# All token-expert rows of a layer gathered once, in expert order, each pair taking its rows at an offset, and the scatter of a pair one pair later

## The chip, the core and the metric

One core of a Trainium2 chip runs the whole program. The metric is the time of one execution on the device in microseconds (us), the median of several runs. The engines are TensorE (PE; its weight loads are shown as PEld), VectorE (DVE), ScalarE (ACT), GpSimd (POOL) and SyncE (SP), which here only issues DMAs. SBUF is the on-chip memory, PSUM the accumulators that TensorE writes (8 banks of 128 x 512 f32).

## The reference

Two trunk layers (DEPTH 2) over 128 context and 128 latent tokens, D_MODEL 1024, all in f32. Each layer has norms, an input projection, attention and gated linear attention (GLA), an output projection, and then a grouped mixture of experts, the part that the change touches:

```python
def grouped_moe(h, router_w, router_bias, w_gate, w_up, w_down):
    hf = h.reshape(b * t, d)
    scores = jax.nn.sigmoid(jnp.matmul(hf, router_w))
    ...                                    # best group of 4 experts, top 2 inside it: top_idx, gates
    act = jax.nn.silu(jnp.einsum('nd,edf->nef', hf, w_gate)) * jnp.einsum('nd,edf->nef', hf, w_up)
    y = jnp.einsum('nef,efd->nd', act * gates[..., None].astype(act.dtype), w_down)
```

There are 16 experts with D_EXPERT 512. Each of the 256 tokens (both groups together) goes to 2 experts, so a layer has 512 token-expert rows. One expert holds 6 MB of weights (gate, up and down, 2 MB each), and a layer's experts 96 MB.

## The kernel before

Routing (L1384 to L1437). DVE turns the scores into `sel` (1 where a token goes to an expert) with a chain of some 25 small operations, TensorE counts with the matrices `before` and `ones` how many earlier tokens chose the same expert (L743 to L748), and DVE makes of it `posm`, the place of a token among the rows of each expert, and `npass`. An expert is given SLOTS = 64 rows per pass, and here one pass does it. Meanwhile TensorE turns the layer's normed activations so that tokens lie on partitions (`h2tok`, L729), and computes modulation columns of the next layer (`ada_a` L428, `ada_b` L437, on DVE `ada_bias` L1195).

Experts go in 8 pairs. For each pair (`expert_pair`, L779): DVE `onehots` (L1454, L1455) compares `posm` with 1..64 and writes two one-hot matrices, `gg` (0 or 1) and `gw` (gate weights). TensorE `gather` (L769) multiplies `h2tok` by `gg`: 16 products of 128x128 by 128x128 in two halves give the pair's 128 rows with channels on partitions, and ACT copies them to `hg`. The gate and up products (L801) read `hg` and the weights in two halves of the channels (`kh`): the first half ends with `m_rows`, the second with `m_gu`. Activations are turned (L824), the down products (L815) give `yy`, `gw` is turned (L777, `turn_gates`), and eight scatter products (L853) of `yy` with the turned gates give the pair's contribution to all 256 tokens, which DVE adds into `x` (L1480, 16 operations a pair). TensorE's order inside a pair is: gate and up, turn half 0, gather half 0 of the next pair, down half 0, turn half 1, gather half 1 of the next pair, down half 1, turn the next gates, scatter. The first pair's gather stands ahead of the loop. L853 writes two PSUM banks in turn, so its third group waits until DVE has added the first.

Weights. `ring` has 6 slots of 2 MB. A pair takes all six as units 0 to 5: gate and up of the first channel half (0 and 1, one per expert), of the second half (2 and 3), and down (4 and 5). SP loads the next unit into a slot as soon as TensorE has finished with what is in it (`expert_use`, L351): units 0 and 1 after `m_rows`, 2 and 3 after `m_gu`, 4 and 5 after each half of the down products. In addition units 0 to 2 of pair 4 have room of their own (`more`, `mixer`) and are loaded ahead of the loop (L385 to L389). Each unit is two DMAs of 1 MB. Behind the expert loads SP goes on with the next layer's `w_ada` and `w_in` into the same slots.

Layer 1 begins when all of `x` is there (`x_done`, L1498).

Of the kernel before, what the change touches and what calls it, by code (L numbers as in the profile page):

```python
# [22 lines left out]
P = 128  # L23
T = 128
# [40 lines left out]
SLOTS = 64  # L65
PAIRS = NE // 2
# [7 lines left out]
CONSTS = [("ident", P), ("ones", P), ("before", P), ("slot", SLOTS), ("cos", HD), ("sin", HD), ("order_g", NG),  # L74
# [76 lines left out]
def build(nc, xT, consts, params, lparams, w_ada, w_in, w_pa, w_pb, w_out, w_gate, w_up, w_down,  # L151
          yT, new_k, new_v, new_state):
    ctx = ExitStack()
    with ctx:
# [27 lines left out]
        npass = sb("npass", [1, LAYERS], I32)  # L182
        ps = ctx.enter_context(nc.psum_tensor("ps", [P, 8, 512], F32))
# [46 lines left out]
        gg = tmf[:, 3840:4096].rearrange("p (s n) -> p s n", s=S)  # L230
        gw = tmf[:, 4096:4352].rearrange("p (s n) -> p s n", s=S)
        h2tok = sgb[:, :, :].rearrange("p (s a) n -> p s (a n)", s=S)
# [4 lines left out]
        gates = st[:, S * NE:2 * S * NE].rearrange("p (s e) -> p s e", s=S)  # L237

# [34 lines left out]
        m_onehot, m_gather, m_hg = per_layer("m_onehot"), per_layer("m_gather"), per_layer("m_hg")  # L273
# [55 lines left out]
        def _(sp):  # L329
# [84 lines left out]
        def _(pe):  # L414
# [86 lines left out]
            for l in range(LAYERS):  # L501
# [109 lines left out]
                pe.wait_ge(in_d, 16)  # L611
# [131 lines left out]
                for s in range(S):  # L743
                    if s:
                        pe.matmul(ps[:, 1, 64 + NE:64 + 2 * NE], ones, sel[:, 0, :], start=True, stop=False)
                    pe.matmul(ps[:, 1, 64 + s * NE:64 + (s + 1) * NE], C("before"), sel[:, s, :], start=s == 0, stop=True)
                for s in range(S):
                    mm = pe.matmul(ps[:, 1, 128:128 + NE], ones, sel[:, s, :], start=s == 0, stop=s == 1)  # L748
# [10 lines left out]
                for s_ in (m_gather[l], m_gwt[l], m_rows[l], *m_gu[l], m_at[l], *m_dn[l], m_scat[l]):  # L759
                    pe.sem_inc(s_, 1)  # L760
                pe.wait_ge(ada_mod, ada_before_experts(l) + len(win))
                def gather(pss, pr, b):

                    if b == 0:
                        pe.wait_ge(m_onehot[l], pss * PAIRS + pr + 2)
# [875 lines left out]
```

## Time and profile before

| | us |
|---|---|
| median of 3 runs | 1132.73 (1131.31 to 1132.93) |
| the profiled execution | 1133.58 |
| its span in the profile | 1131.5 |
| PE busy | 1041.4 (92%) |
| PE weight loads busy | 616.4 (54%) |
| DVE, ACT, POOL busy | 354.0, 220.8, 87.1 |
| read from HBM | 309.65 MB |

The profile is one execution seen by the hardware profiler. Times inside it count from the start of the span, and the 2.1 us between the span and the execution's own time lie around it. A busy share says how long an engine had work in it, not that it worked at its peak; f32 products appear as two instructions each. "Idle before" is the time an engine stood still ahead of an instruction, followed by what released it. The DMA share is the mean busy share of the 16 DMA engines.

The layers' expert stages, from the first gate product to the last addition into `x`, run from 343.2 to 581.7 us and from 889.6 to 1128.1 us.

### The profile page before, as it was taken

How to read it: one execution, taken by the hardware profiler on the slowest of the kernel's cores; microseconds unless marked ns; L12 is line 12 of the kernel's file. 1: busy time of each engine (PE TensorE's matmuls, PEld its weight loads, DVE VectorE, ACT ScalarE, POOL GpSimd, SP SyncE). 2: the span in 40 equal slices, each digit the busy share in tenths (PEclk: the TensorE clock that was granted, in tenths of full speed). 3: DMA queues.
4: the chain of work that ended last, by engine and by line, in shares of the span. 5: the costliest groups of instructions: out<-in, count | busy, mean ns of one | idle time of the engine just before them, and what ended most of it. 6: DMA issues, size and time to landing. Idle time of an engine off the chain costs nothing.

```text
span 1131.5 us, 13591 instructions
## 1 busy us (share of the span) xinstructions
PE 1041.4 (92%) x5214; PEld 616.4 (54%) x5214; DVE 354.0 (31%) x930; ACT 220.8 (20%) x459; POOL 87.1 (8%) x52
## 2 busy tenths in 40 slices
PE   5899999978969999999989999998797899999997
PEld 2348876646835444444434687765585444444442
DVE  2124123772151222222240411168424222222222
ACT  2103223311131111111130222241103111111110
POOL 0000005620000000000000000255100000000000
PEclk9899999989989999999999999999898899999999
DMA  9985334079798999989997632242379399999994
GB/s 360 394 304 187 103 122 149 1 288 344 279 344 301 395 395 388 384 332 395 395 389 286 219 135 89 75 149 102 131 257 363 142 395 395 392 374 354 363 392 173
DMA packets 136432, 312.15 MB, mean 276 GB/s; under 512 B 4097, under 2 KB 6273, under 8 KB 136129
## 3 DMA queue, kind: packets, MB, share of 16 engines
q1 hardware_dynamic: 135808, 309.14, 73.6%
q0 software_dynamic: 576, 2.36, 0.5%
q8 instruction: 32, 0.52, 0.2%
q14 instruction: 16, 0.12, 0.0%
HBM read 309.65 MB, written 1.84 MB: 275 GB/s over the span
## 4 chain that ended last, share of the span: by engine, by line
PE 84%; DVE 9%; ACT 3%; issue 2%; DMA 2%; SPq 1%; DVEq 0%; ACTq 0%
PE ps L801 20%; PE ps L815 10%; PE ps L448 10%; PE ps L533 7%; PE ps L769 5%; PE ps L707 5%; PE ps L853 4%; PE ps L638 3%; PE ps L696 3%; PE ps L551 2%; PE ps L428 2%; PE ps L623 2%; PE ps L461 2%; DMA ring<-w_ada 2%; DVE x L1480 2%
## 5 line engine op out<-in xcount | busy, mean ns | idle before, releaser
L801 PE MATMUL ps<-ring,tmq 128*64 128x512 f32 x928 | 209.4, 594 | 0.0
L881 ACT ACTIVATE tmq<-ps 128x512 f32<-128x512 f32 (+3 forms) x152 | 74.2, 490 | 316.7 <-PE ps L533 88.6
L801 PEld LDWEIGHTS ps<-ring,tmq 128*64 128x64 f32 x928 | 67.5, 137 | 124.2 <-issue 124.2
L1480 DVE SCALAR_TENSOR_TENSOR x<-ps,mod,x 128x128 f32<-128x128 f32 x256 | 69.1, 344 | 180.5 <-PE ps L853 180.5
L815 PE MATMUL ps<-ring,tmq 128*64 128x512 f32 x512 | 116.9, 598 | 2.0 <-ACT tmq L881 2.0
L448 PE MATMUL ps<-more,ring 128*128 128x256 f32 x512 | 114.3, 381 | 0.5 <-ACT more L881 0.5
L448 PEld LDWEIGHTS ps<-more,ring 128*128 128x128 f32 x512 | 96.1, 190 | 16.8 <-issue 3.8
L533 PE MATMUL ps<-ring,more 128*128 128x512 f32 (+1 forms) x256 | 99.1, 548 | 2.9 <-DVE more L1186 2.9
L533 PEld LDWEIGHTS ps<-ring,more 128*128 128x128 f32 x256 | 48.8, 192 | 52.0 <-issue 50.4
L769 PE MATMUL ps<-tmq,sgb 128*128 128x128 f32 x512 | 65.5, 284 | 6.7 <-DVE tmq L1455 6.7
L853 PE MATMUL ps<-tmq 128*128 128x256 f32 x256 | 65.1, 393 | 5.7 <-DVE x L1480 5.7
L1469 DVE TENSOR_TENSOR tmq<-tmq,ps 128x256 f32<-128x256 f32 x32 | 13.5, 422 | 173.2 <-ACT tmq L1100 173.2
L815 PEld LDWEIGHTS ps<-ring,tmq 128*64 128x64 f32 x512 | 34.0, 136 | 61.1 <-issue 54.7
L769 PEld LDWEIGHTS ps<-tmq,sgb 128*128 128x128 f32 x512 | 62.7, 200 | 7.0 <-DVE tmq L1455 7.0
L707 PE MATMUL ps<-more,ring 128*128 128x256 f32 x256 | 57.2, 379 | 0.0
L853 PEld LDWEIGHTS ps<-tmq 128*128 128x128 f32 x256 | 44.7, 189 | 22.8 <-DVE x L1480 17.0
L428 PE MATMUL ps<-ring,cs 128*32 128x512 f32 x384 | 50.4, 647 | 4.5 <-DMA ring<-w_ada 4.5
L1100 ACT ACTIVATE tmq<-ps 128x256 f32<-128x256 f32 x32 | 12.3, 383 | 209.5 <-PE ps L801 209.5
L707 PEld LDWEIGHTS ps<-more,ring 128*128 128x128 f32 x256 | 48.6, 190 | 6.6
L1533 POOL TENSOR_TENSOR mixer<-tmq,more 128x896 f32<-128x896 f32 x16 | 44.4, 2776 | 71.3 <-ACT more L1021 71.3
L1523 POOL TENSOR_TENSOR more<-tmq,cst 128x896 f32<-128x896 f32 x16 | 33.4, 2085 | 164.6 <-PE ps L582 152.9
L638 PE MATMUL ps<-mixer 128*128 128x128 f32 x224 | 31.5, 297 | 7.2 <-DVE qin L1323 5.6
(192 smaller groups left out, 951.2 us busy)
## 6 DMA issues: line engine op xcount, KB each, us to landing
ring<-w_down SPq DMA_DIRECT2D x64, 1024.0 KB, 14.1
ring<-w_gate SPq DMA_DIRECT2D x58, 1024.0 KB, 11.2
ring<-w_up SPq DMA_DIRECT2D x58, 1024.0 KB, 13.4
ring<-w_ada SPq DMA_DIRECT2D x24, 2048.0 KB, 9.0
ring<-w_in SPq DMA_DIRECT2D x16, 2048.0 KB, 17.6
ring<-w_out SPq DMA_DIRECT2D x4, 2048.0 KB, 8.5
ring<-w_pa SPq DMA_DIRECT2D x2, 2048.0 KB, 7.8
ring<-w_pb SPq DMA_DIRECT2D x2, 2048.0 KB, 8.4
```

The source lines that it names most:

```text
L428: mm = pe.matmul(ps[j:j + 32, 7, :], cs[:, k, :], w[:, k, :], start=k < 4, stop=k >= 4)
L448: mm = pe.matmul(ps[:, 5, i * NT:(i + 1) * NT], w[:, k, m * P:(m + 1) * P], h[:, k, :], start=k == 0, stop=k == KT - 1)
L533: mm = pe.matmul(ps[:, n % 4, 0:cols], h[:, k, (n % 2) * T:(n % 2) * T + T], w[:, k, 0:cols], start=i == 0, stop=i == KT - 1)
L638: mm = pe.matmul(ps[:, 2 + v // 4, (v % 4) * T:(v % 4 + 1) * T], lhs, rhs, start=True, stop=True)
L707: mm = pe.matmul(ps[:, 4 + b % 4, (b // 4) * NT:(b // 4 + 1) * NT], w[:, k, (b % 4) * P:(b % 4 + 1) * P], sga[:, k, :], start=k == 0, stop ...
L769: mm = pe.matmul(ps[:, 4 + b, j * P:(j + 1) * P], h2tok[:, s, k * P:(k + 1) * P], gg[:, s, :], start=s == 0, stop=s == 1)
L801: mm = pe.matmul(ps[r:r + SLOTS, half, :].rearrange("p (j n) -> p j n", j=2), hg[:, k, r:r + SLOTS], gu_unit(l, kh, e, in_more)[:, :, kk, ...
L815: mm = pe.matmul(ps[r:r + SLOTS, 2 + n, :], at_[:, k, r:r + SLOTS], down_unit(l, k // 2)[:, e, k % 2, n * 512:(n + 1) * 512], start=k == 0 ...
L853: mm = pe.matmul(ps[:, 4 + f % 2, j * NT:(j + 1) * NT], yy[:, k * P:(k + 1) * P], gwt, start=True, stop=True)
L881: return act.activation(out, in_, ACT.Copy, scale=scale)
L1480: ins = dve.scalar_tensor_tensor(x[:, k, c], ps[:, 4 + f % 2, j * NT + s * T:j * NT + (s + 1) * T], mod[:, l, 40 + k, s:s + 1], x[:, k, c] ...
L1533: pool.tensor_tensor(ke, ks.unsqueeze(1).to_broadcast([P, LEVELS, T]), e[:, 0:LV_COLS].rearrange("p (v t) -> p v t", t=T), ALU.mult).then_ ...
```

## The change

Once per layer all 512 rows are gathered, sorted by expert, into `hrows`, in four chunks of 128 rows. `hrows` lies where the GLA constants lay, so those are loaded again in layer 1. For this, TensorE also counts the rows of all earlier experts (`before_e`), DVE makes for each chunk a one-hot matrix of twice the tokens (`row_onehots`), and ACT copies each chunk. A pair no longer gathers: ACT reads the starts of its two experts (`starts`) and copies 64 rows from each into `hg` (`windows`). `onehots` makes only `gw`. The scatter of a pair moves into the next pair, between its two turns of activations, and uses three PSUM banks; the last scatter stands behind the loop. The diff, cut to its core:

```diff
+CONSTS = [("ident", P), ("ones", P), ("before", P), ("slot", P), ("chunk", ROWS // P), ("cos", HD), ("sin", HD), ("order_g", NG),
...
+        hrows = cst[:, C_LATE:C_LATE + KT * ROWS].rearrange("p (k n) -> p k n", k=KT)
 sync
+                    if l and ORDER[n] == (l, "gates", 0):
+                        sp.wait_ge(m_hg[l - 1], passes * (2 * PAIRS) + 1)
+                        sp.dma_start(cst[:, C_LATE:CW], consts[:, C_LATE:CW]).then_inc(in_d, 16)
 tensor
                 for s in range(S):
+                    pe.matmul(ps[:, 1, 64 + s * NE:64 + (s + 1) * NE], C("before"), sel[:, s, :], start=True, stop=False)
                     if s:
-                        pe.matmul(ps[:, 1, 64 + NE:64 + 2 * NE], ones, sel[:, 0, :], start=True, stop=False)
-                    pe.matmul(ps[:, 1, 64 + s * NE:64 + (s + 1) * NE], C("before"), sel[:, s, :], start=s == 0, stop=True)
+                        pe.matmul(ps[:, 1, 64 + NE:64 + 2 * NE], ones, sel[:, 0, :], start=False, stop=False)
+                    mm = pe.matmul(ps[:, 1, 64 + s * NE:64 + (s + 1) * NE], ones, before_e, start=False, stop=True)
+                mm.then_inc(pos_mm, 1)
+                pe.matmul(ps[:, 0, 96:96 + NE], ones, before_e, start=True, stop=True)
...
                 pe.wait_ge(h2_copied, 4 * (l + 1))
+                pe.wait_ge(ada_mod, ada_before_experts(l) + len(win))
+                for c in range(ROWS // P):
+                    pe.wait_ge(row_onehot, (ROWS // P) * l + c + 1)
+                    for b in range(2):
+                        if c >= 2:
+                            pe.wait_ge(row_copied, 2 * ((ROWS // P) * l + c - 2) + b + 1)
+                        for j in range(4):
+                            k = 4 * b + j
+                            for s in range(S):
+                                mm = pe.matmul(ps[:, 2 + 2 * (c % 2) + b, j * P:(j + 1) * P], h2tok[:, s, k * P:(k + 1) * P],
+                                               gg[:, s, c * P:(c + 1) * P], start=s == 0, stop=s == 1)
+                        mm.then_inc(row_mm, 1)
+                pe.wait_ge(row_copied, 2 * (ROWS // P) * (l + 1))
                 pe.wait_ge(routed, l + 1)
...
-                        pe.wait_ge(m_hg[l], q * 2 + 2 + kh)
+                        if kh == 0:
+                            pe.wait_ge(m_hg[l], q * 2 + 3)
...
-                        if not last:
-                            gather(pss, pr + 1, half)
+                    turn(0)
+                    if not first:
+                        scatter(q - 1)
+                    turn(1)
+                    pe.wait_ge(m_y[l], q * 2 + 1)
 scalar
                 act.wait_ge(kv_out, 32 * (l + 1))
+                for c in range(ROWS // P):
+                    for b in range(2):
+                        act.wait_ge(row_mm, 2 * ((ROWS // P) * l + c) + b + 1)
+                        copy(hrows[:, 4 * b:4 * b + 4, c * P:(c + 1) * P],
+                             ps[:, 2 + 2 * (c % 2) + b, :].rearrange("p (a n) -> p a n", a=4)).then_inc(row_copied, 1)
+                act.wait_ge(row_copied, 2 * (ROWS // P) * (l + 1))
                 act.wait_ge(routed, l + 1)
...
                 act.preload_act_table(ACT.Sigmoid)
+                def windows(q, pr):
+                    at = [act.value_load(starts[0:1, bass.ds(pr * 2 + e, 1)], min_val=0, max_val=LAST_WINDOW)
+                          for e in range(2)]
+                    act.wait_ge(m_gu[l][1], q + 1)
+                    for e in range(2):
+                        copy(hg[:, :, e * SLOTS:(e + 1) * SLOTS], hrows[:, :, bass.ds(at[e], SLOTS)]).then_inc(m_hg[l], 1)
...
-                    if not last:
-                        turned_gates(q + 1)
+                    turned_gates(q)
 vector
+                first_max(biased, t4, NE, C("order_e"), order_of[:, 1, :])
+                dve.tensor_tensor(sel, t3, t4, ALU.add)
+                link(dve.tensor_tensor(both, C("order_e").unsqueeze(1).unsqueeze(1).to_broadcast([P, 2, S, NE]),
+                                       each(order_of, [P, 2, S, NE]), ALU.is_lt))
+                dve.tensor_reduce(before_e, rs[:, 160:224].rearrange("p (a e) -> p e a", e=NE), AX,
+                                  ALU.add).then_inc(sel_ready, 1)
+                dve.wait_ge(pos_mm, 2 * l + 1)
+                at_rows = ps[:, 1, 64:64 + 2 * NE].rearrange("p (s e) -> p s e", s=S)
+                link(dve.tensor_tensor(both, rt[:, 3:5, :, :], at_rows.unsqueeze(1).to_broadcast([P, 2, S, NE]), ALU.mult))
+                link(dve.tensor_reduce(token_rows.rearrange("p (a s) -> p a s", a=2), both, AX, ALU.add))
+                link(dve.tensor_tensor(chunk_rows, token_rows.rearrange("p (a s) -> p a s", a=2).unsqueeze(1)
+                                       .to_broadcast([P, ROWS // P, 2, S]),
+                                       C("chunk").unsqueeze(2).unsqueeze(2).to_broadcast([P, ROWS // P, 2, S]), ALU.subtract))
+                dve.wait_ge(kv_out, 32 * (l + 1))
+
+                def row_onehots(c):
+                    for s in range(S):
+                        g = gg[:, s, c * P:(c + 1) * P]
+                        ins = dve.tensor_scalar(g, C("slot"), chunk_rows[:, c, 0, s:s + 1], None, ALU.is_equal)
+                    link(ins)
+                    for s in range(S):
+                        g = gg[:, s, c * P:(c + 1) * P]
+                        ins = dve.scalar_tensor_tensor(g, C("slot"), chunk_rows[:, c, 1, s:s + 1], g, ALU.is_equal, ALU.add)
+                    ins.then_inc(row_onehot, 1)
+
+                row_onehots(0)
+                dve.wait_ge(pos_mm, 2 * l + 2)
...
                 dve.tensor_copy(npass[0:1, l:l + 1], sm[0:1, 12:13]).then_inc(routed, 1)
-
-                link(dve.scalar_tensor_tensor(posm, ps[:, 1, 64:64 + 2 * NE].rearrange("p (s e) -> p s e", s=S), 1.0,
-                                              sel, ALU.add, ALU.mult))
+                row_onehots(1)
+                dve.tensor_copy(rowpos, at_rows)
+                dve.tensor_copy(base, ps[:, 0, 96:96 + NE])
+                link(dve.tensor_scalar(window_at, ps[:, 0, 96:96 + NE], float(LAST_WINDOW), None, ALU.min))
+                dve.tensor_copy(starts[0:1, :], window_at[0:1, :]).then_inc(m_starts[l], 1)
+                row_onehots(2)
+                row_onehots(3)
+
+                def places():
+                    link(dve.tensor_tensor(posm, rowpos, rows(window_at, [P, S, NE]), ALU.subtract))
+                    link(dve.scalar_tensor_tensor(posm, posm, 1.0, sel, ALU.add, ALU.mult))
+
+                places()
...
+                    first = pss * PAIRS
+                    activate(first)
+                    onehots(1, first + 1)
+                    with dve.Fori(1, PAIRS - 1) as pr:
                         q = pss * PAIRS + pr
+                        activate(q)
+                        add_experts(q - 1)
                         onehots(pr + 1, q + 1)
-                        activate(q)
-                        add_experts(q)
-
-                    dve.tensor_scalar(posm, posm, -float(SLOTS), None, ALU.add).then_inc(m_shift[l], 1)
-                    dve.wait_ge(m_shift[l], pss + 1)
-                    onehots(0, pss * PAIRS + PAIRS)
-                    activate(pss * PAIRS + (PAIRS - 1))
-                    add_experts(pss * PAIRS + (PAIRS - 1))
+                    last = pss * PAIRS + (PAIRS - 1)
+                    activate(last)
+                    add_experts(last - 1)
+                    next_windows(pss)
+                    onehots(0, last + 1)
+                    add_experts(last)
```

The lines "sync", "tensor", "scalar" and "vector" name the engine of what follows. The four operations on `gates` and the `ada_bias` calls of `window(l)[2:]` still stand behind `places()`, ahead of the first `onehots`.

## Rows read from the trace of the kernel before

**Rows 1.** The page, span in 40 slices of 28.3 us: GB/s.
```profile
GB/s 360 394 304 187 103 122 149 1 288 344 279 344 301 395 395 388 384 332 395 395 389 286 219 135 89 75 149 102 131 257 363 142 395 395 392 374 354 363 392 173
```
**Rows 2.** Stretches of layer 0's experts: time, busy of five engines, PEclk, DMA share, GB/s.
```profile
373.20:403.20 30.00, 29.64 (x153) 13.69 (x152) 7.56 (x29) 4.30 (x9) 0.00 (x0) 1.00 1.04 395
...
504.00:564.00 60.00, 59.28 (x304) 27.37 (x302) 15.27 (x57) 8.62 (x19) 0.00 (x0) 1.00 1.04 395
```
**Rows 3.** Stretches where the transfers start and stop, both layers, same columns.
```profile
346.00:348.00 2.00, 2.00 (x12) 0.57 (x8) 0.00 (x0) 0.00 (x0) 0.00 (x0) 1.00 0.02 7
...
350.00:352.00 2.00, 2.00 (x12) 0.71 (x10) 0.00 (x0) 0.00 (x0) 0.00 (x0) 1.00 0.21 51
352.00:354.00 2.00, 2.00 (x12) 0.58 (x10) 0.00 (x0) 0.12 (x1) 0.00 (x0) 1.00 0.82 276
...
499.00:502.00 3.00, 3.00 (x16) 1.00 (x14) 0.00 (x0) 0.00 (x0) 0.00 (x0) 1.00 0.14 27
...
898.00:900.00 2.00, 2.00 (x12) 0.67 (x10) 0.00 (x0) 0.00 (x0) 0.00 (x0) 1.00 0.82 273
```
**Rows 4.** SP's issues in order of time: start, duration, destination and source.
```profile
280.51 0.37 SPq L346 DMA_DIRECT2D more<-w_gate  x1
...
335.27 0.78 SPq L346 DMA_DIRECT2D more<-w_up  x1
350.52 0.40 SPq L346 DMA_DIRECT2D ring<-w_gate  x1
```
**Rows 5.** PE in order of time, pair 2 of layer 0: start, duration, line, count.
```profile
403.19 13.95 PE L801 MATMUL ps<-ring,tmq 128*64 128x512 f32 x64
...
417.35 1.95 PE L769 MATMUL ps<-tmq,sgb 128*128 128x128 f32 x16
419.23 3.65 PE L815 MATMUL ps<-ring,tmq 128*64 128x512 f32 x16
...
431.08 2.16 PE L853 MATMUL ps<-tmq 128*128 128x256 f32 x8 [0.35 <-DVE x L1480]
433.17 13.95 PE L801 MATMUL ps<-ring,tmq 128*64 128x512 f32 x64
```
**Rows 6.** All engines, end of layer 0's last pair, in order of time.
```profile
576.06 1.99 PE L853 MATMUL ps<-tmq 128*128 128x256 f32 x8
...
579.58 2.16 DVE L1480 SCALAR_TENSOR_TENSOR x<-ps,mod,x 128x128 f32<-128x128 f32 x8 [0.19 <-PE ps L853]
```
**Rows 7.** All engines, routing of layer 0 up to the first pair, in order of time.
```profile
328.81 0.40 PE L746 MATMUL ps<-rs,cst 128*128 128x16 f32 x2 [2.04 <-DVE rs L1418]
...
330.20 0.17 DVE L1423 TENSOR_REDUCE sm<-ps 128x1 f32<-128x16 f32 x1 [1.15 <-PE ps L748]
...
334.97 1.28 ACT L1084 ACT_TABLE_LOAD   x1 [0.54 <-issue]
...
337.61 5.47 PE L769 MATMUL ps<-tmq,sgb 128*128 128x128 f32 x32 [2.47 <-DVE tmq L1455]
...
343.23 2.36 PE L801 MATMUL ps<-ring,tmq 128*64 128x512 f32 x9
```
**Rows 8.** PE in layer 1's routing, in order of time.
```profile
877.51 0.61 PE L746 MATMUL ps<-rs,cst 128*128 128x16 f32 x2 [3.48 <-DVE rs L1418]
...
889.56 2.79 PE L801 MATMUL ps<-ring,tmq 128*64 128x512 f32 x12
```
**Rows 9.** VectorE and ScalarE on 128x128 and 128x512 tiles, layer 0's routing.
```profile
316.23 2.14 DVE L1186 TENSOR_SCALAR more<-more,modA,mod 128x128 f32<-128x128 f32 x8
...
322.65 1.06 ACT L881 ACTIVATE sgb<-ps 128x512 f32<-128x512 f32 x2
```
**Rows 10.** PE: L696 in both layers, and the wait ahead of layer 1's.
```profile
264.99 14.05 PE L696 MATMUL ps<-more,ring 128*128 128x256 f32 x64 [0.83 <-ACT more L881]
...
808.14 1.11 PE L688 MATMUL ps<-cst,tmq 128*128 128x128 f32 x4 [4.52 <-DVE tmq L1350]
810.03 16.81 PE L696 MATMUL ps<-more,ring 128*128 128x256 f32 x64 [0.78 <-ACT more L881]
```

More of the change, by code:

```diff
@@ L65 @@
 SLOTS = 64
+ROWS = 2 * NT
+LAST_WINDOW = ROWS - SLOTS
 PAIRS = NE // 2
@@ L182, in build @@
         npass = sb("npass", [1, LAYERS], I32)
+        starts = sb("starts", [1, NE], I32)
         ps = ctx.enter_context(nc.psum_tensor("ps", [P, 8, 512], F32))
@@ L778, in turn_gates, with scatter, expert_pair @@
                     mm.then_inc(m_gwt[l], 1)
-                def expert_pair(pss, pr, in_more=False, later=False, last=False):
+                def scatter(q):
+                    pe.wait_ge(m_gwt_copied[l], q + 2)
+                    for f in range(4):
+                        if f % 2 == 0:
+                            pe.wait_ge(m_y[l], q * 2 + 2 + f // 2)
+                        if f in (0, 3):
+                            pe.wait_ge(m_x[l], q * 4 + (2 if f else 1))
+                        for j in range(2):
+                            k = 2 * f + j
+                            mm = pe.matmul(ps[:, (4, 5, 7, 4)[f], j * NT:(j + 1) * NT], yy[:, k * P:(k + 1) * P], gwt,
+                                           start=True, stop=True)
+                        mm.then_inc(m_scat[l], 1)
+                def expert_pair(pss, pr, in_more=False, later=False, first=False):
                     q = pss * PAIRS + pr
@@ L818, in down, with turn @@
                         return mm
-                    for half in range(2):
+                    def turn(half):
                         pe.wait_ge(m_act[l], q * 2 + 2 + half)
@@ L826, in expert_pair @@
                         mm.then_inc(m_at[l], 1)
-                        if not last:
-                            gather(pss, pr + 1, half)
+                    turn(0)
[3 more added lines that the diff above has]
+                    pe.wait_ge(m_y[l], q * 2 + 1)
+                    for half in range(2):
                         pe.wait_ge(m_at_copied[l], q * 2 + 2 + half)
@@ L1094, in turned_gates, with expert_pair @@
                     copy(gwt, ps[:, 7, 0:NT]).then_inc(m_gwt_copied[l], 1)
-                def expert_pair(q, last):
+                def expert_pair(q, pr, last):
                     for half in range(2):
@@ L1106, in expert_pair @@
                              ).then_inc(m_at_copied[l], 1)
-                        if not last:
-                            gathered(q + 1, half)
+                        if half == 0 and not last:
+                            windows(q + 1, pr + 1)
                     for n in range(2):
@@ L1572, in shape_constants @@
     put("before", u < t)
-    put("slot", np.arange(1, SLOTS + 1)[None])
+    put("slot", np.arange(1, P + 1)[None])
+    put("chunk", np.arange(0, ROWS, P)[None] - 1)
     inv = (np.float32(ROPE_THETA) ** (-np.arange(0, HD // 2, 2, dtype=np.float32) / np.float32(HD // 2))).astype(np.float32)
```

127 lines of the change are left out of this document (55 added, 72 removed).

## The prediction

> **What bounds the kernel now.** I read the page first. TensorE is busy 92% of the span and the chain of work that ended last is 84% TensorE, which would make any matmul saved a gain. The 40 slices say something else beside it: in both expert stages the transfers run at 374 to 395 GB/s in all but a few slices [rows 1], and 395 occurs six times and is never passed, which looks like a ceiling. The stretches of layer 0's experts confirm it: over 30 and over 60 us the DMA share is 1.04, all 16 engines busy, at 395 GB/s, while the PE clock is granted in full and PE is busy 29.6 of 30 us [rows 2]. So two things are nearly full at once, and I compare them pair by pair. A pair loads 12 DMAs of 1 MB, 12.58 MB, which at 395 GB/s take 31.9 us. TensorE takes 29.98 us a pair (start of a pair's gate products to the next, 403.19 to 433.17 [rows 5]). The loads are the slower of the two. TensorE doesn't wait for them only because 9 of the layer's 48 units are there ahead of pair 0: SP issues them, 18 DMAs, from 280.5 to 335.3 us and then nothing until 350.5 [rows 4].
>
> When do transfers stand still? From 346 to about 352.3 us (7 GB/s, then 51, then 276 [rows 3]), since all slots are full and pair 0 frees its first only after half its gate products, 7 us in; and around 500 us for some 5 us (27 GB/s [rows 3]), where the three units loaded ahead for pair 4 leave SP without a free slot. In layer 1 the restart is at 898.6, 9.0 us behind the first gate product of 889.56 [rows 3, 8]; in layer 0 it is 9.2 us behind 343.2 [rows 3, 7].
>
> Write a layer from the first gate product (T) to the last addition. To load after T: (48 - 9) units of 2.097 MB = 81.8 MB, at 395 GB/s 207.1 us. Old layer 0: 9.2 + 207.1 + 6 standing still (the 5 around 500 and 1 elsewhere) = T + 222.3, that is, the last down weights land at 565.5; the last addition ends at 579.58 + 2.16 = 581.7 [rows 6], T + 238.5, 16.2 behind them. Layer 1 has the same length to 0.1 us. So the loads could be at most 6 us earlier, however fast TensorE becomes.
>
> **The change part by part.**
>
> Per pair, TensorE: the two half gathers go, 2 x 1.88 us (417.35 to 419.23), and the 0.35 us stall of the scatter on DVE [rows 5]: 29.98 - 3.76 - 0.35 = 25.9 us. Over 7 pairs that is 28.8 us of TensorE work, all of it on today's path. But 25.9 is 6 below the 31.9 of the loads, so TensorE now waits for weights from pair 1 on. A faster pair frees slots earlier, and that is all it can give.
>
> What the loads gain: the standing still around 500 us goes. Something smaller replaces it. At pair 4 only units 3 to 5 are to be loaded, and unit 4's slot is freed by pair 3's down products. With TensorE waiting for weights, unit 3's transfer ends 5.3 us after pair 3's last weights landed, while the slot comes free some 4 to 6 us after them and 2 us pass from issue to data (350.5 to 352.3, [rows 3, 4]): 1 to 3 us, I take 2.
>
> The end of the stage: unit 3 of pair 7 lands 10.6 us before the last unit (two units of 5.3). Behind it TensorE must do 7.0 of gate products, two turns of 0.35 (the rest of a pair's 29.98), the moved scatter of pair 6 with 3.6 and down products of 7.3 [rows 5]: 8.0 us behind the last landing. Then the last copy of `yy`, and only behind it the copy of the turned gates (before, that one was long done): 1.2. The first addition comes 1.1 later and sixteen at 0.27 (8 in 2.16 [rows 6]) take 4.3. That is 14.6 us behind the last landing, unless the clock is low.
>
> The clock: in layer 1 a wait of 4.5 us stands shortly ahead of L696's 64 products, which take 16.81 us in place of 14.05 [rows 10]: part of them ran at 1.2 in place of 2.4 GHz, 2.8 us more. The first gather, behind 2.5 us of wait, takes 5.47 for what takes 3.7 in a pair [rows 5, 7], 1.8 more. In the new steady state TensorE stands still 10.6 - 7.0 = 3.6 us between the first and second half of each pair's gate products. I take 1.8 for each such restart. Inside pairs the 6 us of slack cover it, at the end of the stage nothing does: 14.6 + 1.8 = 16.4. It is 0 if the clock holds, and 2.8 at the other end. The Trainium skill (TensorE: Matmul & The Clock Gate, HAM oscillation) describes this: bursts of products separated by waits for DMA start each time on the throttled clock. By it the 1.8 would be paid, without it my sum would be 3.6 lower for both ends.
>
> So the new stage from T' on: 9.2 + 1.8 (pair 0 too starts behind a wait now, and its m_rows comes later) + 207.1 + 2 + 16.4 = 236.5, against 238.5. A gain of 2.0 us a layer.
>
> Ahead of the stage, layer 0, the work that stands before T. Old: first counting product 328.8, counts read by DVE 330.2, first gather 337.6, T = 343.2 [rows 7]. New, with 0.22 us for a small linked DVE operation and 0.26 for a 128x128 one (8 in 2.14 [rows 9]): two more operations ahead of `sel_ready`, +0.4. The first signal comes behind five counting products, as the only one did before: DVE reads at 330.6. Three operations, 0.65. The first one-hot, four operations, 1.15: 332.4. The chain to `npass`, seven operations of which four are linked, 1.05. Second one-hot 1.15, `rowpos` to `starts` 0.6, third and fourth 2.3, `places` 0.45, gates 0.9, `ada_bias` 0.4: 339.2. Only now may TensorE turn the last window unit (`ada_b`, which waits for `ada_mod`, queued on DVE behind the four one-hots), 0.7, and DVE adds its bias, 0.5: 340.4. TensorE waits for exactly that ahead of the row products, though the first one-hot has been there for 8 us. The row products: four chunks of 16, each as large as a pair's gather, 4 x 3.6 = 14.4, and 1.8 for the clock: 356.6. The old first gather is one of these four, the other three are new work on the path. Then ACT alone, in line: last copy 0.65 (2 in 1.06 [rows 9]); `npass` into a register and five semaphores 0.54 to 1.0, I take 0.75; the table load 1.28, which so far lay beside TensorE's wait [rows 7] and is queued behind the row copies now; the starts into registers, not shown in the trace, between 0 (hidden beside the table load) and 0.6, I take 0.3; two copies of 64 rows 1.06. T' = 360.7, 17.5 later. SP, DMA and ring are idle meanwhile: every slot is full since 346.
>
> Layer 1: counting starts at 877.5, on the low clock (0.61 us for what takes 0.40 [rows 7, 8]), +0.4; five products 2.2, and 0.25: 880.3; three operations and the one-hot: 882.2. No window unit is left to wait for (both came earlier), and the later one-hots come each 1.2 to 2.2 apart, faster than a chunk. 882.2 + 16.2 = 898.4, and the same 4.1 of ACT: T' = 902.5, 12.9 behind 889.56.
>
> Edits at nothing: the constants again, 2.16 MB or 5.5 us of transfer, go between `w_in` and the gates' weights, where the slice from 650 us has 135 GB/s [rows 1]; without that cover they would cost 5.5. ACT's copies of windows and DVE's fewer one-hots inside pairs lie under 6 us of slack. SP's new wait is long satisfied. The slightly larger first constants, 0.1 us.
>
> Sum: layer 0 17.5 - 2.0 = 15.5; layer 1 12.9 - 2.0 = 10.9; together +26.4 on the profiled execution's 1133.6: 1160.0. That execution is 0.9 above the median of the runs, so the forecast is 1159.1 us, slower by 2.3%.
>
> **The rivals.**
>
> Faster, because the transfers have room above 395. The other side begins where a layer's 81.8 MB take 13.2 us less: 193.9 us, 422 GB/s. For it: the rates below 395 in some stretches show that it isn't the same everywhere. Against it: DMA share 1.04 with 395 over 60 us [rows 2], the same 395 in six slices [rows 1], and that today's pairs already ask for 12.58 MB in 30 us, 419 GB/s, and get 395. If TensorE alone set the pace (12.58 MB in 25.9 us, 486 GB/s), a stage would be 22.3 + 7 x 25.9 + 6.5 = 210 us: 1133 + 30.4 - 57 = 1106. The Trainium skill (DMA: Bandwidth & Descriptors, Specifications) gives 435 GB/s for the fabric and some 358 for HBM per core; 395 lies between, so the measurement decides. By 435 the loads would take 188.0 us, 1159 - 38 = 1121.
>
> A smaller shift: the row products of layer 0 hidden behind the routing's end, or one-hots twice as fast. Shifts of 11 and 7 give 1133 + 18 - 4 = 1147. Against it: the waits named above, and that TensorE's 14.4 us follow the first one-hot in either layer.
>
> A larger loss: the low clock costs 2.8 at each of the four places and lasts so long in the waiting pairs that some of the 6 us slack is used up; with T' 2 us later: 1170.
>
> **How the numbers follow.** Loads as the bound with shifts near mine 0.70; smaller shift 0.13; larger loss 0.07; faster by either way 0.08; about even 0.02. All clocks high (-7.2), the gap at pair 4 at 1 (-2) and T' 2 us early (-4) give 1146; the opposite ends 1170. The range 1142 to 1170 takes in the smaller shift and most of the larger loss, and leaves out the faster cases. A difference of 0.2% (2.3 us) is about what a measurement of this kernel can tell from no change. Slower 0.89, same 0.02, faster 0.09.
>
> **What would show it.** First gate products near 360.7, and about 13 later in layer 1 counted from its routing. In the pairs TensorE waits for DMA, first in pair 1's second half, with 31.9 us between the starts of pairs 2 and 3, and 395 GB/s in stretches. Transfers dead from 346 to about 371. Row products of layer 0 starting at 340.4 behind `ada_mod`, not behind a one-hot. Clock low at the first gate products. I am wrong if pairs take 26 us, or any long stretch shows over 400 GB/s, or if the row products end before 350.

## The result: slower by 3.1%, and the profile after

The changed kernel takes 1167.6 us (median of 4 runs, 1167.12 to 1168.71) where the kernel before, beside it, takes 1132.46 (4 runs, 1131.31 to 1132.93): a ratio of 1.0313 (95%: 1.0297 to 1.0329). The forecast was 1159.1 within 1142 to 1170, and slower. The profiled execution took 1167.12 us, its span is 1165.3.

The page after, its span, engines, slices of 29.1 us, and the shares of the chain that ended last:

```profile
span 1165.3 us, 13157 instructions
PE 1025.0 (88%) x4970; PEld 597.9 (51%) x4970; DVE 354.5 (30%) x922; ACT 228.0 (20%) x476; POOL 87.1 (7%) x52
...
GB/s 361 395 310 145 145 73 145 39 358 346 277 289 102 395 395 394 337 395 395 395 389 336 219 139 78 95 123 145 82 324 325 1 373 392 393 366 394 393 392 144
...
PE 64%; DMA 12%; SPq 10%; DVE 8%; ACT 3%; issue 2%; ACTq 0%; DVEq 0%
```

PE fell from 92% to 88% busy and from 84% to 64% of the chain; DMA and SP's issues took its place. Slices at 395 still stand out as the most that occurs [rows 1]. The 102 and the 1 are the stretches ahead of the expert stages; both are deeper than before.

TensorE in order of time, layer 0 (start, duration, line, count, wait ahead), then the start of layer 1's stage and the end of layer 0's:

```profile
328.15 0.40 PE L760 MATMUL ps<-rs,cst 128*128 128x16 f32 x2 [2.45 <-DVE rs L1450]
...
339.32 16.54 PE L784 MATMUL ps<-tmq,sgb 128*128 128x128 f32 x128 [0.53 <-issue]
...
360.34 15.65 PE L839 MATMUL ps<-ring,tmq 128*64 128x512 f32 x64 [4.48 <-ACT tmq L904]
...
394.90 8.68 PE L839 MATMUL ps<-ring,tmq 128*64 128x512 f32 x32 [2.67 <-DMA ring<-w_up]
...
416.16 7.09 PE L839 MATMUL ps<-ring,tmq 128*64 128x512 f32 x32 [1.15 <-DMA ring<-w_up]
...
448.13 7.09 PE L839 MATMUL ps<-ring,tmq 128*64 128x512 f32 x32
458.74 8.78 PE L839 MATMUL ps<-ring,tmq 128*64 128x512 f32 x32 [3.52 <-DMA ring<-w_up]
...
574.77 8.78 PE L839 MATMUL ps<-ring,tmq 128*64 128x512 f32 x32 [3.58 <-DMA ring<-w_up]
...
922.82 15.65 PE L839 MATMUL ps<-ring,tmq 128*64 128x512 f32 x64 [4.26 <-ACT tmq L904]
...
1021.26 7.09 PE L839 MATMUL ps<-ring,tmq 128*64 128x512 f32 x32 [3.56 <-DMA ring<-w_up]
...
1135.52 8.72 PE L839 MATMUL ps<-ring,tmq 128*64 128x512 f32 x32 [3.68 <-DMA ring<-w_up]
```

What to see: 21 us of row products and of ACT's work behind them stand between the routing and the first gate product, which moved from 343.23 [rows 7] to 360.34 and from 889.56 [rows 8] to 922.82. In pair 1's second half (394.90) TensorE waits for DMA for the first time, and from then on in pairs 2, 3, 6 and 7; in pairs 4 and 5 it doesn't, since three units of pair 4 lie ready. (Pairs are counted from 0.) Pairs 2 and 3 start 31.97 us apart, where the kernel before took 29.98 [rows 5].

The same stretches as windows (time, busy of five engines, PEclk, DMA share, GB/s), with the gap around pair 4 in either layer (455 to 487 and 1018 to 1050):

```profile
346.00:371.00 25.00, 20.52 (x131) 13.15 (x131) 0.00 (x0) 6.01 (x9) 0.00 (x0) 0.93 0.04 9
371.00:404.00 33.00, 29.30 (x129) 9.49 (x126) 3.50 (x10) 4.80 (x11) 0.00 (x0) 0.95 1.04 390
404.00:460.00 56.00, 47.66 (x208) 19.16 (x208) 12.80 (x46) 7.58 (x17) 0.00 (x0) 0.94 1.05 392
...
455.00:487.00 32.00, 28.48 (x126) 11.23 (x126) 6.83 (x24) 4.17 (x9) 0.00 (x0) 0.95 0.92 349
...
517.00:580.00 63.00, 53.22 (x228) 20.83 (x226) 12.81 (x46) 7.94 (x17) 0.00 (x0) 0.92 1.04 394
...
1018.00:1050.00 32.00, 28.74 (x134) 11.55 (x136) 6.83 (x24) 4.16 (x9) 0.00 (x0) 1.00 0.98 369
...
1135.00:1140.00 5.00, 4.49 (x14) 1.43 (x16) 0.00 (x0) 0.00 (x0) 0.00 (x0) 0.66 1.02 406
```

The loads stand still for 25 us (346 to 371; before, some 6 [rows 3]). From 404 to 460 TensorE is idle for 8 of 56 us, and the transfers still move 392 GB/s: what was TensorE's work became TensorE's waiting.

Where the 33.8 us of span came from (1131.5 for the kernel before's span to 1165.3), cut at the routing's last choice (the operation of L1418 before, L1447 after), the first gate product and the last addition:

| stretch | before | after | difference | forecast |
|---|---|---|---|---|
| start to routing, layer 0 | 328.56 | 327.47 | -1.1 | 0 |
| routing to first gate product, layer 0 | 14.67 | 32.87 | +18.2 | +17.5 |
| expert stage, layer 0 | 238.5 | 240.8 | +2.3 | -2.0 |
| between the stages, up to layer 1's routing | 295.5 | 295.3 | -0.2 | 0 |
| routing to first gate product, layer 1 | 12.30 | 26.36 | +14.1 | +12.9 |
| expert stage, layer 1 | 238.5 | 239.0 | +0.5 | -2.0 |
| sum | | | +33.8 | +26.4 |

### The profile page after: what moved, and what is told of

It is laid out like the page before. It is cut to its first block, busy times and chain, and to the rows that moved or that the text cites. A ratio compares the mean times of both kernels' runs of the same rounds, so it can differ in the third digit from the quotient of the medians.

```text
span 1165.3 us, 13157 instructions
## 1 busy us (share of the span) xinstructions
PE 1025.0 (88%) x4970; PEld 597.9 (51%) x4970; DVE 354.5 (30%) x922; ACT 228.0 (20%) x476; POOL 87.1 (7%) x52
## 4 chain that ended last, share of the span: by engine, by line
PE 64%; DMA 12%; SPq 10%; DVE 8%; ACT 3%; issue 2%; ACTq 0%; DVEq 0%
PE ps L839 13%; DMA ring<-w_up 10%; PE ps L464 10%; SPq L359 9%; PE ps L549 7%; PE ps L851 5%; PE ps L723 5%; PE ps L784 3%; PE ps L654 3%; PE ps L712 3%; PE ps L567 2%; PE ps L639 2%; PE ps L813 2%; PE ps L477 2%; PE ps L444 2%
## 5 line engine op out<-in xcount | busy, mean ns | idle before, releaser
L839 PE MATMUL ps<-ring,tmq 128*64 128x512 f32 x928 | 231.8, 643 | 52.6 <-DMA ring<-w_up 43.7
L839 PEld LDWEIGHTS ps<-ring,tmq 128*64 128x64 f32 x928 | 71.9, 147 | 193.4 <-issue 140.6
L851 PE MATMUL ps<-ring,tmq 128*64 128x512 f32 x512 | 113.4, 595 | 0.0
L904 ACT ACTIVATE tmq<-ps 128x256 f32<-128x256 f32 (+3 forms) x120 | 53.6, 460 | 229.8 <-PE ps L851 94.7
L851 PEld LDWEIGHTS ps<-ring,tmq 128*64 128x64 f32 x512 | 35.3, 137 | 66.6 <-issue 66.6
L813 PE MATMUL ps<-tmq 128*128 128x256 f32 x256 | 58.1, 380 | 1.6 <-ACT tmq L904 1.6
L813 PEld LDWEIGHTS ps<-tmq 128*128 128x128 f32 x256 | 47.4, 190 | 7.8 <-issue 2.0
L1515 DVE TENSOR_SCALAR tmq<-cst,st 128x64 f32<-128x64 f32 x72 | 17.7, 310 | 100.4 <-PE ps L800 99.7
L784 PE MATMUL ps<-tmq,sgb 128*128 128x128 f32 x256 | 33.5, 300 | 1.4 <-DVE tmq L1471 0.8
## 6 DMA issues: line engine op xcount, KB each, us to landing
ring<-w_up SPq DMA_DIRECT2D x58, 1024.0 KB, 14.4
```

Source lines behind the costliest of these rows:

```text
L784: mm = pe.matmul(ps[:, 2 + 2 * (c % 2) + b, j * P:(j + 1) * P], h2tok[:, s, k * P:(k + 1) * P], gg[:, s, c * P:(c + 1) * P], start=s == 0, ...
L813: mm = pe.matmul(ps[:, (4, 5, 7, 4)[f], j * NT:(j + 1) * NT], yy[:, k * P:(k + 1) * P], gwt, start=True, stop=True)
L839: mm = pe.matmul(ps[r:r + SLOTS, half, :].rearrange("p (j n) -> p j n", j=2), hg[:, k, r:r + SLOTS], gu_unit(l, kh, e, in_more)[:, :, kk, ...
L851: mm = pe.matmul(ps[r:r + SLOTS, 2 + n, :], at_[:, k, r:r + SLOTS], down_unit(l, k // 2)[:, e, k % 2, n * 512:(n + 1) * 512], start=k == 0 ...
L904: return act.activation(out, in_, ACT.Copy, scale=scale)
```

## The experiments

My theory: the loads bound the stage at about 395 GB/s, so the TensorE work taken out of the pairs becomes waiting; and the row products, with ACT's chain behind them, stand on the path in full while the loads stand still. The rivals: TensorE still bounds the stages and something else lengthened them; or the row products hide; or the clock and the later scatter cost what was lost. Each ratio is to the kernel before, timed on the same chip, with its 95% interval; that kernel had a median of 1131.81, 1132.8 and 1133.64 us in the three groups (runs 1-4, 5-8, 9-12).

**Half the loads (1 and 2).** Each expert DMA brings only half of its columns, in the changed kernel and in the one before; the rest of the weights in the slots is stale. The down weights are halved in the same way. Runs 1, 2, 3 and 9 leave values out, so in them the number of passes is held at one. The diff, cut:

```diff
-src, dst = src[:, kh * KH:(kh + 1) * KH, :], gu_unit(l, kh, e, in_more)[:, j]
+src, dst = src[:, kh * KH:(kh + 1) * KH, 0:FE // 2], gu_unit(l, kh, e, in_more)[:, j, :, 0:FE // 2]
```

> The changed kernel with every expert weight transfer cut to half its columns (0.5 MB in place of 1 MB), so that half of each expert's weights are stale data; the number of passes is held at one. TensorE does the same products. If the loads bound the changed kernel's pairs: nothing waits for DMA any more, pairs of 25.3 us as in the two unstarved ones of its trace, first one 24.8, last scatter and additions 6.2, a stage of 208 us in place of 240.8 and 239.0: 1167.6 - 63.6 = 1104 us. If the pairs wait for something else (the copies of windows on ACT, the order of DVE), the time stays above 1160.

> The kernel before with the same halved expert transfers and one pass. If TensorE sets its pace, the stages stay 238.5 us long and the time is 1132 us, within 2 us. If the loads already bound it too, it gets faster by up to the 6 us a layer in which they stood still. Together with the halved changed kernel: where loads are no bound the change is faster by some 28 us (2.5%), and with full loads slower by 35; if instead the change costs the same 35 us here too, loads are not the reason.

Measured: the changed kernel 1106.78 us (2 runs), 0.9777 (0.974 to 0.9814); the one before 1133.37 (8 runs), 0.9993 (0.9975 to 1.0012). TensorE of the changed kernel with half the loads:

```profile
361.33 15.65 PE L839 MATMUL ps<-ring,tmq 128*64 128x512 f32 x64 [4.48 <-ACT tmq L904]
...
386.13 13.95 PE L839 MATMUL ps<-ring,tmq 128*64 128x512 f32 x64
400.29 3.62 PE L813 MATMUL ps<-tmq 128*128 128x256 f32 x16
...
411.44 13.95 PE L839 MATMUL ps<-ring,tmq 128*64 128x512 f32 x64
```

No wait for DMA is left, a pair takes 25.3 us (386.13 to 411.44; I had 25.9), layer 0's stage 208.2 us in place of 240.8. So the changed loop does save what it removes, and the bytes take it back: with half of them the change is a gain of 26.6 us, with all of them a loss of 35.1. The kernel before doesn't move (its stages are 238.5 us in both cases): its TensorE covers either.

**The work out of the loop alone (3).** The kernel before, with 2 of 8 products in each half gather of the pairs:

```diff
-for j in range(4):
+for j in (range(4) if first else (3,)):
```

> The kernel before in which each gather inside the loop does only 2 of its 8 products per half (the rest of the pair's gathered rows are stale), one pass held; nothing of the new row phase is added. TensorE's pair falls from 29.98 to 27.3 us. Loads as the bound: 9.2 us to the first data, 207.1 of transfer and some 3 at a rate a little under 395, 4 standing still at pair 4, 12 behind the last landing: a stage of 235 us in place of 238.5, in all 1126 us (1122 to 1129). TensorE as the bound: 7 pairs by 2.7 us by 2 layers less, 1095 us.

Measured: 1124.42 us (4 runs), 0.9916 (0.9885 to 0.9946). 2.8 us of TensorE less in each of 14 pairs are 39 us of work, and 7.4 came off the time (the stages: 5.6 and 1.9). TensorE, layer 0's pairs 3 and 7:

```profile
427.67 7.09 PE L801 MATMUL ps<-ring,tmq 128*64 128x512 f32 x32 [0.43 <-DMA ring<-w_up]
438.39 8.78 PE L801 MATMUL ps<-ring,tmq 128*64 128x512 f32 x32 [3.63 <-DMA ring<-w_up]
...
553.36 7.09 PE L801 MATMUL ps<-ring,tmq 128*64 128x512 f32 x32 [2.76 <-DMA ring<-w_up]
```

The waits of the changed kernel stand here too, without any of its other edits. The rival with TensorE as the bound is out.

**The scatter's place (4).** The changed kernel, each pair's scatter at its own end again (on DVE the additions move with it; cut):

```diff
-                    if not first:
-                        scatter(q - 1)
                     turn(1)
...
                     turn_gates(q)
+                    scatter(q)
```

> The changed kernel with the scatter of each pair back at the end of its own pair (the one part undone), so TensorE waits about 2 us more in each pair for copies. Loads as the bound: those waits lie in slack; the end of the stage loses pair 6's scatter of 3.5 us and gains a wait of 1, and slots 4 and 5 come free 2.4 us sooner, which also narrows the gap at pair 4: 3 to 4 us less a layer, 1160 us. If TensorE's work in the pairs counted, 2 us by 7 by 2 more: about 1194 us.

Measured: 1162.52 us (4 runs), 1.0269 (1.0248 to 1.029). The stages shrank by 4.4 and 3.7 us. Of these, 4.1 and 2.3 lie behind the landing of the last gate-and-up unit (26.4 and 26.3 us up to the last addition before, 22.3 and 24.0 now); in layer 0 1.7 of them are the clock, 7.09 in place of 8.78 for these products. So a layer pays 2.3 to 2.4 us for the scatter of pair 6 that stands behind the last landing now, and the rest of the loss is elsewhere.

**The clock (5 and 12).** Products whose result nobody reads, 18 (4.2 us) ahead of the first pair; in run 5 also 14 between the gate halves of every pair.

```diff
+for _ in range(18):
+    pe.matmul(ps[:, 6, 0:P], ident, h2tok[:, 0, 0:P], start=True, stop=True)
 pe.wait_ge(row_copied, 2 * (ROWS // P) * (l + 1))
```

> The changed kernel with products that nobody reads put where TensorE only waits: 18 between the row products and the first pair (4.0 us of the 4.3 to 4.5 it waits there) and 14 between the halves of each pair's gate and up products (3.1 of 3.6). If what the trace shows at 1.2 GHz (the first pair's first half, the second half behind a wait for weights) is the clock and lies on the path, the first slots come free 1.7 us sooner in both layers, the gap at pair 4 of layer 0 shrinks by 1.7 and each stage's end by 1.7: 1167.6 - 8.5 = 1159 us. If the clock costs nothing on the path, 1167.6 or a little above.

Measured for run 5: 1164.43 us (4 runs), 1.0275 (1.025 to 1.0301): I had the direction, not the size. (The execution in the profile, at 1168.56, is 4.1 us above the median.) Layer 0's halves of gate products all took 7.09, and its stage 237.6 (-3.2); layer 1's stage took 240.1 (+1.1), with one half of 10.07 in pair 3, behind a wait of 2.70. From pair 4 on, where three units lie in reserve, TensorE isn't waiting, and there the 3.4 us of added products are work of their own:

```profile
1100.00:1140.00 40.00, 40.00 (x214) 19.18 (x212) 7.57 (x28) 4.20 (x10) 0.00 (x0) 1.00 1.04 395
```

So run 12 kept only the 18:

> The changed kernel with products that nobody reads only ahead of the first pair (18, 4.2 us), none inside the pairs, where they became work of their own after pair 4. If the low clock of the first pair's first half delays the restart of the loads: its 15.65 us of gate products fall to 13.95, and 1.7 us a layer come through: 1167.6 - 3.4 = 1164 us. If not, 1167.6.

Measured: 1163.99 us (6 runs), 1.0262 (1.0231 to 1.0293), the expected time. The first pair's gate products take 13.95, and pair 7's second half of gate products, which waits for the last gate-and-up unit, starts sooner behind the stage's start: 211.0 us in layer 0 (without the 18: 214.4), 210.9 in layer 1 (212.7). But the stages are 3.5 us shorter each in its profile, 237.3 and 235.5, and only 1.7 of each is the first pair: the rest is pair 3's clock in layer 0 (below) and in layer 1 pair 7's second half, 7.09 in place of 8.72, which products ahead of the first pair can't be credited with. That the time still agrees is in part luck: the routing of layer 0 began 3.7 us later here (331.82 in place of 328.15). In the fourteen profiles it begins between 327.75 and 331.82; the first 60 us had a granted clock of 0.86 in runs 12, 2 and 5, the three latest, and of 0.89 to 0.94 in the others. So a time says less than the stretches do. TensorE in layer 0, the first pair and pair 3:

```profile
360.35 4.18 PE L788 MATMUL ps<-sgb,cst 128*128 128x128 f32 x36
365.09 13.95 PE L841 MATMUL ps<-ring,tmq 128*64 128x512 f32 x64 [0.56 <-ACT tmq L906]
...
451.06 8.51 PE L841 MATMUL ps<-ring,tmq 128*64 128x512 f32 x32 [2.75 <-DMA ring<-w_up]
461.72 7.09 PE L841 MATMUL ps<-ring,tmq 128*64 128x512 f32 x32 [2.15 <-DMA ring<-w_up]
```

**A shorter approach (6).** The changed kernel with ACT's table load ahead of its row copies and the last two `ada_bias` calls between the one-hots (cut):

```diff
+act.preload_act_table(ACT.Sigmoid)
 for c in range(ROWS // P):
...
 row_onehots(1)
+for w in window(l)[2:3]:
+    ada_bias(*w)
...
 row_onehots(3)
+for w in window(l)[3:]:
+    ada_bias(*w)
```

> The changed kernel with a shorter way to the first pair and nothing else changed: ACT's table load ahead of the row copies in place of behind them (1.28 us in both layers), and DVE adds the bias of the last two modulation units between the one-hots in place of behind the gates, so that layer 0's row products start some 2.9 us sooner. If the first pair's start is what starts the transfers again and the approach counts in full: 5.5 us less, 1162 us. If it is covered by loads that run anyway: 1167.6.

Measured: 1162.0 us (4 runs), 1.025 (1.022 to 1.0279). The time is the expected one, its places are not. Counted from the routing's last choice (1.0 later here), the row products begin 2.7 us sooner (337.64) and the first gate product 3.1 sooner (358.25); layer 1 gains nothing. The wait ahead of the gate products stays 4.46 us, so the table load was not what TensorE waited for: between ACT's last row copy and its first window copy 2.6 us pass with the table load in it (the changed kernel) and 2.6 without. The rest is the stages: 237.3 (-3.5) and 241.2 (+2.2). These stages are the same instructions, and they differ by 4 us; the reason is below.

**The row products' length (9).** The changed kernel, chunks 1 to 3 with 2 of 8 products in each half:

```diff
-for j in range(4):
+for j in (range(4) if c == 0 else (3,)):
```

> The changed kernel with 2 of the 8 products per half in row chunks 1 to 3 (most of those rows are stale), one pass held; every wait, copy and one-hot is still there. If the three chunks beyond the first are what the longer approach mainly consists of, the first pair starts 3 x 2.7 = 8 us sooner in both layers (in layer 1 a little less, where the third and fourth one-hot become the last to arrive) and all of it comes through, since no load runs meanwhile: 1167.6 - 15.5 = 1152 us. If the loads in the pairs swallowed it, 1167.6.

Measured: 1154.81 us (4 runs), 1.0178 (1.0138 to 1.0219), 12.8 below the changed kernel.

```profile
339.39 8.49 PE L784 MATMUL ps<-tmq,sgb 128*128 128x128 f32 x56 [0.53 <-issue]
...
352.62 16.23 PE L839 MATMUL ps<-ring,tmq 128*64 128x512 f32 x64 [4.74 <-ACT tmq L904]
```

8.05 us less of row products, and counted from the routing's last choice the first gate product comes 7.8 sooner in either layer: their time is paid nearly in full. Nothing hides them. Of these 15.6 us the stages take 3.6 back (241.3 and 242.1): 2.2 by pair 3's clock in layer 1 (below), most of the rest by the first gate products, 16.23 and 16.61 in place of 15.65.

**Versions that should gain (7, 8, 10, 11).** Run 7 is the kernel before with four banks for the scatter, so that it needn't wait for DVE's additions. Run 8 adds 6 or 9 unread products ahead of the first gather, against the low clock there. Run 10 also puts DVE's first one-hots ahead of the last `ada_bias`, and has 4 unread products in place of 6 in layer 0. The diff of run 8, cut:

```diff
-if f >= 2:
-    pe.wait_ge(m_x[l], q * 4 + f)
-mm = pe.matmul(ps[:, 4 + f % 2, ...
+mm = pe.matmul(ps[:, (4, 5, 2, 3)[f], ...
...
+for _ in range((6, 9)[l]):
+    pe.matmul(ps[:, 0, 0:P], ident, h2tok[:, 0, 0:P], start=True, stop=True)
```

> The kernel before with its scatter in four PSUM banks (4, 5, 2, 3) in place of two, which takes away the 0.35 us stall of TensorE on DVE in each of 16 pairs and adds nothing. The loads still have some 6 us of standing still a layer, so the full 16 x 0.35 = 5.7 us should come through: 1127 us. If the loads were the only bound of the kernel before, no difference.

> The same with products that nobody reads while TensorE waits for the first one-hots ahead of the first gather (6 in layer 0, 9 in layer 1), so that the gather starts at 2.4 GHz: its 32 instructions 3.7 us in place of 5.4, and a layer's whole stage 1.7 sooner. Some 3.4 us below the kernel with four banks: 1124 us. If the short run of products doesn't raise the clock, 1127, or more where it overruns the wait.

> The kernel before with four scatter banks and products ahead of the first gather, and in addition DVE's first one-hots ahead of the last modulation biases, so that in layer 0 the first gather waits only for the bias (335.6) and not for 1.6 us of one-hots behind it. 2 us below 1123.3 us: 1121 us. If the gather's start is not what layer 0 waits for, 1123.

Measured: 1127.95 (12 runs), 0.9953 (0.9936 to 0.997); 1123.25 (6 runs), 0.9914 (0.9894 to 0.9934); 1122.87 (6 runs), 0.9905 (0.9872 to 0.9937). Runs 7 and 8 gain what was expected; run 10 can't be told from run 8. In run 8 the first gather takes 3.84 us (5.47 before [rows 7]):

```profile
337.39 3.84 PE L771 MATMUL ps<-tmq,sgb 128*128 128x128 f32 x32 [1.13 <-DVE tmq L1455]
...
877.21 3.84 PE L771 MATMUL ps<-tmq,sgb 128*128 128x128 f32 x32 [0.31 <-DVE tmq L1455]
```

Run 7's layer 0 gather took 3.84 too, with nothing added, so in layer 0 the products can't be credited; in layer 1 run 7 had 5.53, and the 1.7 us are theirs.

Run 11 is the changed kernel mended: only chunk 0 of the rows ahead of the stage, chunks 1 to 3 inside pairs 0 to 2, where TensorE would wait anyway, each pair's own scatter, and run 6's place for the table load. TensorE's part of the diff, cut:

```diff
-for c in range(ROWS // P):
-    ...
+rows_of(0)
 pe.wait_ge(row_copied, 2 * (ROWS // P) * l + 2)
...
 turn(0)
+if chunk:
+    pe.wait_ge(m_x[l], q * 4 + 1)
+    rows_of(chunk)
 turn(1)
```

> The changed kernel mended: only the first chunk of 128 rows is made ahead of the pairs, chunks 1 to 3 inside pairs 0 to 2 (in TensorE's slack under the loads), each pair's scatter in its own pair, the table load ahead of the row copies, DVE's other one-hots behind the first pair's. It is written for one pass. If the loss is the approach and the pairs are bound by loads: the first pair starts 0.8 us later than in the kernel before, the stages are 236.4 and 235.3 us long as with the scatter in its own pair: 1132.5 + 1.6 - 5.3 = 1129 us, against 1167.6 of the changed kernel. If the later chunks delay the release of slots, up to 1140.

Measured: 1134.5 us (12 runs), 1.0009 (0.9987 to 1.0031): the whole loss is gone, the hoped-for gain isn't there. Its stages are the shortest of the changed form, 235.9 and 233.6 us. The miss is the approach of layer 0:

```profile
340.97 6.59 PE L782 MATMUL ps<-tmq,sgb 128*128 128x128 f32 x32 [0.53 <-issue]
...
352.01 16.43 PE L839 MATMUL ps<-ring,tmq 128*64 128x512 f32 x64 [4.46 <-ACT tmq L908]
```

One chunk took 6.59 us where it takes 3.74 inside a pair, and the first gate products 16.43 for 13.95: the routing ran on the low clock here. With the 4.46 of ACT, from the first counting product to the first gate product it is 21.5 us in layer 0 and 14.7 in layer 1, against 14.4 and 12.05 before. What the stages give (2.6 and 4.9) the approaches take (7.1 and 2.6).

## Why the prediction was right, and where its size was off

**The bound.** Right. The step "the loads are the slower of the two" carried the sign. All that was to show it did: 31.97 us between pairs 2 and 3 (31.9), the first wait for DMA in pair 1's second half, long stretches of 390 to 394 GB/s. The faster rivals needed over 422 GB/s over a stage; in no run with full loads did a stretch of 30 us pass 397, and halving the bytes (runs 1, 2) turned loss into gain. The Trainium skill (DMA: Bandwidth & Descriptors, Where 436 GB/s comes from) says that some 358 GB/s per core bind transfers from HBM, beside its own 425 measured with one core. The trace doesn't agree with 358 as the bound: this kernel, on one core, holds 390 to 395 in its long stretches, between the two.

**The approach.** Right within 1.2 us. Row products at 339.3, straight behind `ada_mod` and with all four one-hots ready, as said (340.4, from a routing that began 1.1 later); 16.54 and 17.00 us long for 16.2; ACT's line behind them 4.48 and 4.26 for 4.1. The 4.1 is luck in part: it counted 1.28 for the table load and 1.05 for the reads into registers, and run 6 shows 2.6 us of reads and waits with the table load elsewhere. Two wrong terms nearly cancelled. Transfers dead until 371. Run 9 shows that this time is paid nearly one for one.

**The stage.** The restart, 11.0 us behind the first gate product, came as forecast, and so did the end: from the landing of pair 7's unit 3 to the last addition I had 10.6 + 16.4 = 27.0; it took 26.4 (574.77 to 601.17) and 26.3. What is left is the time from the restart to that landing: 77.6 MB, 196.4 us at 395, and 2 for the gap at pair 4. It took 203.4 and 201.7, so 7.0 and 5.3 us above 196.4 in place of 2. Windows over these two stretches (371.34 to 574.77 and 933.82 to 1135.52) show 385 and 388 GB/s, that is, 78.3 MB in either, which 395 GB/s would move in 198.2 us. So 5.2 and 3.6 us are a rate below 395: 3.8 and 2.1 of them in the gap at pair 4, 1.4 and 1.5 elsewhere. The other 1.8 us of either layer are 0.7 MB more than the 37 units hold. Layer 1, where nothing is loaded behind the experts, shows whose bytes they are:

```profile
1140.00:1142.00 2.00, 2.00 (x12) 0.64 (x10) 0.52 (x2) 0.38 (x1) 0.00 (x0) 1.00 1.03 412
1142.00:1143.00 1.00, 1.00 (x8) 0.35 (x6) 0.33 (x1) 0.00 (x0) 0.00 (x0) 1.00 1.02 410
1143.00:1144.00 1.00, 1.00 (x6) 0.14 (x2) 0.00 (x0) 0.00 (x0) 0.00 (x0) 1.00 0.65 258
1144.00:1145.00 1.00, 1.00 (x7) 0.78 (x6) 0.30 (x1) 0.66 (x2) 0.00 (x0) 1.00 0.18 74
1145.00:1146.00 1.00, 1.00 (x7) 0.87 (x6) 0.97 (x4) 0.11 (x1) 0.00 (x0) 1.00 0.00 0
```

With the window from 1135 to 1140 above, 3.4 MB move behind 1135.52, when unit 3 releases TensorE; units 4 and 5 hold 4.2. So 0.8 MB of them had moved before the release. The forecast let TensorE start when unit 3's bytes were through, two units of 5.3 us ahead of the last; the release came some 2 us later than that. Over the two layers this is the largest term that the stage lacked. Why the release comes so late was not tried.

**A step that failed** in its mechanism is the sentence "Inside pairs the 6 us of slack cover it", of the low clock. The trace agrees with it for every pair but pair 3. There the gate products of the second half free the slot for unit 3 of pair 4, which is the next load in SP's order, and the down products behind them the slot for unit 4. Products that run late there leave the transfers idle twice: from 467 to 470 us they move 59 to 104 GB/s, and from 475 to 477 us 6 and 82. SP's issues of the changed kernel, unit 3's right behind the products of 458.74, and unit 4's behind the first down products:

```profile
467.57 0.38 SPq L359 DMA_DIRECT2D ring<-w_gate  x1
468.00 0.50 SPq L359 DMA_DIRECT2D ring<-w_up  x1
475.19 4.31 SPq L359 DMA_DIRECT2D ring<-w_down  x4
```

All the runs with these pairs and nothing added in them line up by it. Each window has 32 us and begins 3.7 us ahead of that half:

| kernel, layer | pair 3's second half, us | GB/s in the window |
|---|---|---|
| changed, 0 | 8.78 | 348 |
| run 6, 1 | 8.78 | 346 |
| run 9, 0 | 8.78 | 349 |
| run 9, 1 | 8.79 | 342 |
| changed, 1 | 7.09 | 369 |
| run 6, 0 | 7.09 | 370 |
| run 12, 0 | 7.09 | 370 |
| run 12, 1 | 7.09 | 369 |

The two layers of run 4, whose pairs are otherwise made, differ in the same way: 371 with 8.78, 390 with 7.09. My 2 us are the warm case (2.0 to 2.1); the cold one has 3.7 to 4.3. It explains half of the 4 us between run 6's stages of 237.3 and 241.2; most of the other half is pair 7's second half of gate products, 7.09 and 8.78. It is a pattern in eight stages, not a separate trial: run 12 aimed at the first pair and changed pair 3's clock as a by-product. The Trainium skill (TensorE: Matmul & The Clock Gate, HAM oscillation) describes bursts that start on the throttled clock behind each wait for DMA; here that is true often and not always: 8.78 us behind a wait of 3.52, 7.09 behind one of 3.56.

**The sum.** Forecast +26.4; found +33.8: the stages 6.8 more (4.3 and 2.5), the approaches 1.9 more, and 1.3 less elsewhere. Of the stages' 6.8, the late release of unit 3 is some 3.6, rates below 395 away from the gap 2.9, and pair 3's clock 1.8, all of it in layer 0; the ends took 1.3 less than forecast. These terms are good to some 0.3 us each. The larger-loss rival, at 1170, had the clock eating slack, but spread over all pairs and not in one.

## What to carry to other kernels

Before taking work off a busy engine in a loop, divide the bytes of one turn by the rate that the long windows hold: here 31.9 us of loads beside 30.0 of TensorE left nothing for a faster TensorE but one 5 us gap. Work moved from inside such a loop to ahead of it is paid nearly in full where the buffers are full by then and the transfers stand still meanwhile. And "slack covers it" must be asked of each turn by itself: the turn that must free the buffer for the very next load, while nothing else is left to load, has none.

## What the runs showed of the hardware that was not expected

- The clock behind waits of about 3.5 us isn't certain. Of the changed kernel's ten second halves of gate products that wait for DMA (2.67 to 3.68 us), one took 7.09 us, behind a wait of 3.56; seven took 8.43 to 8.79, and two 9.78 and 9.81, behind 3.57 and 3.56. The 7.09 and an 8.78 stand in the same place, pair 3, of the two layers. Other runs have up to 10.05 behind 3.56 (run 6), and 10.07 behind only 2.70 (run 5). Run 7's first gather took 3.84 us in layer 0 behind 2.47, and that of the kernel before 5.47 behind the same [rows 7]. A forecast should hold both.
- The transfer rate is not one number. In the changed kernel's loading stretches the windows of 30 us and more, away from the gap, have 390 to 396 GB/s at a DMA share of 1.03 to 1.05; over 5 us (1135 to 1140) it was 406, at a share of 1.02. The faster stretches are short. TensorE is idle or on the low clock in some of them, but not in all: from 1040 to 1050 us it was busy throughout on the full clock, with 410 GB/s. What makes them faster wasn't tried.
- The same kernel before took 1128.88 to 1141.5 us in 34 runs of the later groups, a wider spread than its first runs showed. Run 7's gain of 0.5% took 12 runs to be told from none.
